# Products of transposed rows that wait for each PSUM bank's low half, in a two-layer encoder kernel

## The chip, the cores and the metric

The kernel runs on one core of a Trainium2 chip. The metric is the device time of one execution in microseconds (us); a median of repeated runs is compared with the median of the kernel before.

## The reference

The reference is an encoder of two layers on 256 tokens of 1024 channels, in float32. Each layer has three sub-layers, each of the form `x + RMSNorm(f(RMSNorm(x)))`:

```python
h = rms_norm(x, mix_pre_g)
y = hybrid_mixer(h, ...)      # h @ w_in; three attention branches; gates; merged @ w_out
x = x + rms_norm(y, mix_post_g)
h = rms_norm(x, mem_pre_g)
y = memory_cross_attention(h, m, wq, wkv, wo)    # (h @ wq), 4 heads over 256 memory rows, o @ wo
x = x + rms_norm(y, mem_post_g)
h = rms_norm(x, ffn_pre_g)
y = swiglu(h, ...) if layer % 2 == 0 else moe_swiglu(h, ...)   # layer 1: top 2 of 8 experts
x = x + rms_norm(y, ffn_post_g)
```

The change is at four products of each layer: `h @ w_in` (its first 1440 columns), `merged @ w_out`, `h @ wq` and `o @ wo`.

## The kernel before

Each engine has its own instruction stream, written out by hand, and the streams meet only at semaphores. Tokens are two tiles of 128 rows (`NT = 2`). For a product, the rows have to stand with the channels on the partitions, so TensorE turns them first: 16 transposes of 128x128 into four PSUM banks (`acc_bank`, banks 4 to 7 in rotation; `c.acc` counts them).

**High and low halves.** Every product is made of three matmuls (`three`, lines 1780 to 1782): high times high, high times low, low times high. So each of the four banks of turned rows is copied out twice. ScalarE writes the high half to `hT_hi` (line 709), and VectorE then subtracts it from the bank, writes the rest to `hT_lo` (line 1123 or 1109), and raises `s_acc_free` by one, which says both that this bank's low half is there and that the bank may be written again. Rows are turned in one of two orders. `split_T_by_tile` (line 1852) takes token tile 0 first (its channel chunks 0 to 3 in the first bank, 4 to 7 in the second), then tile 1 (third and fourth bank). `split_T` with widths (2, 2, 2, 2) (line 1830) puts two channel chunks of both tiles into each bank.

**Weights.** They come from DRAM in units of 128 partitions x up to 1024 numbers (two chunks of 128 channels by 480 or 512 columns in these products). ScalarE splits off the high half of a unit (`act_split`, line 354) and VectorE the low half (`dve_split`, line 359), into a ring of four slots; a slot is free again when TensorE has used its unit (`s_used`). TensorE's `unit` waits for the unit's low half (`s_lo`) and then does 2 chunks x 2 token tiles x 3 = 12 matmuls. A `block` of four units makes 480 or 512 columns for both tiles in two banks; the products here are two blocks (8 units) or, for `w_in`, three. The units of a product are called W0, W1, W2, ... below.

**Order on VectorE around a product.** After the four low halves VectorE splits, at `w_in` and `wq`, unit W1, then does the residual sum of the sub-layer (`residual`, line 1268), and then goes on with W2; at `w_out` it stages a block of memory keys (`staged`, line 1165), multiplies x by the next gain (`residual_gained`, line 1201), and goes on with W2; at `wo` it does the line 1201 multiply (in the first layer after a gain on memory rows, line 1591) and goes on with W3. Both engines split a unit ahead only as far as their hand-written `advance` calls say, and each does its instructions in order: in `linear`, VectorE splits units of the next product before it copies out the last block's result (line 1143).

**TensorE ahead of a product.** `split_ready()` waits until all four low halves are there. At `wq`, and at `w_in` of the second layer, one product of zeros (`turn_over`, line 1803: two passes in the profile) stands between the transposes and that wait; at `w_in` of the first layer there are two. `claim(2)` in `block` waits only for the first two of the four banks, as the block writes these two.

After the last product of layer 1 the experts' weights are loaded by the SP queue (line 411), from the moment when the last unit of `wo` has its low half.

Of the kernel before, what the change touches and what calls it, by code (L numbers as in the profile page):

```python
# [27 lines left out]
W1C, W2C = N1 // 3, N2 // 3  # L28
# [67 lines left out]
def run(work, units=None):  # L96

    for _ in islice(work, units):
        pass
# [35 lines left out]
def build(nc, A):  # L135
# [16 lines left out]
    with ctx:  # L152
        def sb(name, shape, dt=f32):
            return ctx.enter_context(nc.sbuf_tensor(name, shape, dt))

        def sem(name):
            return ctx.enter_context(nc.semaphore(name))
# [10 lines left out]
        hT_hi = sb("hT_hi", [P, 8, SEQ], f32r)  # L168
        hT_lo = sb("hT_lo", [P, 8, SEQ], f32r)
# [103 lines left out]
        s_acc_free = sem("acc_free")  # L273
        s_gexp = sem("gate_tanh_ready")
        s_pt = sem("pt_ready")
        s_pt_copied = sem("pt_copied")
# [45 lines left out]
        def acc_bank(a):  # L322
            return 4 + a % 4
# [4 lines left out]
        def hi_slot(us):  # L328
            return us % UNIT_SLOTS
# [1444 lines left out]
        def _(pe):  # L1774
            T = nc.tensor
            c = Counts()

            def three(out, a_hi, a_lo, b_hi, b_lo, start, stop):

                T.matmul(out, a_hi, b_hi, start=start, stop=False)  # L1780
                T.matmul(out, a_hi, b_lo, start=False, stop=False)  # L1781
                return T.matmul(out, a_lo, b_hi, start=False, stop=stop)  # L1782

            def unit(us, it, nk, w, k0, act, outs, first, last):

                pe.wait_ge(s_lo, it * LOOP_UNITS + (us + 1))
                a_hi, a_lo = act
                for k in range(nk):
                    for a, bk, c0, n in outs:
                        col = k * w + c0  # L1790
                        b_hi = w_hi[:, hi_slot(us), col:col + n]
                        b_lo = w_lo[:, hi_slot(us), col:col + n]
                        ins = three(ps[:, bk, 0:n], a(a_hi, k0 + k), a(a_lo, k0 + k), b_hi, b_lo,
                                    first and k == 0, last and k == nk - 1)
                ins.then_inc(s_used, 1)

            def tok(t):
                return lambda src, k: src[:, k, P * t:P * t + P]

            def turn_over(n, bank=3):  # L1800

                for _ in range(n):
                    T.matmul(ps[:, bank, :], zeros[:, 0:P], zeros[:, :], start=True, stop=True)  # L1803

            def claim(n):

                if c.acc + n > 4:
                    pe.wait_ge(s_acc_free, c.acc + n - 4)

            def block(w, nks, act):  # L1810

                claim(2)
                outs = [(tok(t), acc_bank(c.acc + t), 0, w) for t in range(NT)]
                k0 = 0
                for n, nk in enumerate(nks):
                    unit(c.done, 0, nk, w, k0, act, outs, n == 0, n == len(nks) - 1)
                    c.done += 1
                    k0 += nk
                    if n == len(nks) - 1:
                        c.acc += 2  # L1820
                    yield

            def split_T(src, widths):

                k = 0
                for w in widths:
                    claim(1)
                    for n in range(w * NT):
                        kk, t = k + n // NT, n % NT
                        ins = T.transpose(ps[:, acc_bank(c.acc), P * n:P * n + P], src(t)[:, P * kk:P * kk + P],  # L1830
                                          ident[:, :])
                    ins.then_inc(s_acc, 1)
                    c.acc += 1
                    c.rdy += 1
                    k += w

            def blocks(n, w, nks, act):
                for b in range(n):
                    yield from block(w, nks, act)

            def split_ready():

                pe.wait_ge(s_acc_free, c.acc)

            def split_T_by_tile(src, ready):

                for t in range(NT):
                    ready(t)
                    for k0 in (0, 4):
                        claim(1)  # L1850
                        for n in range(4):
                            ins = T.transpose(ps[:, acc_bank(c.acc), P * n:P * n + P],
                                              src[:, t, P * (k0 + n):P * (k0 + n) + P], ident[:, :])
                        ins.then_inc(s_acc, 1)
                        c.acc += 1
                        c.rdy += 1
# [25 lines left out]
            def fills(n):  # L1882

                for _ in range(n):
                    k, m = c.fill // 4, c.fill % 4
                    if m == 0 and c.kvb:
                        pe.wait_ge(s_kvb, c.kvb)
                    pe.wait_ge(s_mlo, 4 * (k // 4 + 1))
                    unit(c.done, 0, 2, 512, 2 * m, (memT_hi, memT_lo), [(tok(t), t, 0, 512) for t in range(NT)],
                         m == 0, m == 3)  # L1890
                    c.done += 1
                    c.fill += 1
                    if m == 3:
                        c.kvb += 1
# [54 lines left out]
            def gated():  # L1949

                for half in range(2):
                    yield from block(512, (2, 2, 2, 2), (hT_hi, hT_lo))
                    pe.wait_ge(s_outT, 2 * c.branches)
                    yield from block(512, (2, 2), (oT_hi, oT_lo))
# [15 lines left out]
            def gate_up(us, it, step0, j, par, nt, act, half, t0=0):  # L1970

                if half == 0 and j > 0:
                    pe.wait_ge(s_hid, it * 2 + (step0 + j - (0 if nt == 2 else 1)))
                outs = [(tok(t0 + t), 4 + (t if nt == 2 else par), 0, 512) for t in range(nt)]
                for k in range(2):
                    unit(us + k, it, 2, 512, 4 * half + 2 * k, act, outs, half == 0 and k == 0, half == 1 and k == 1)
# [31 lines left out]
            def gained_T(src):  # L2008

                split_T_by_tile(src, lambda t: pe.wait_ge(s_norm, NT * c.pre + t + 1))  # L2010
                c.pre += 1
# [3 lines left out]
            pe.wait_ge(s_ident, 16)  # L2015
            for L in range(DEPTH):
                gained_T(ZU)
                turn_over(2 if L == 0 else 1)
                split_ready()
                w_in = blocks(3, W1C, (2, 2, 2, 2), (hT_hi, hT_lo))  # L2020
                if L == 0:
                    run(w_in, 8)
                    c.pre += 1
# [9 lines left out]
                fills(1)  # L2033
                split_ready()
                run(blocks(2, Q_LORA, (2, 1), (oT_hi, oT_lo)))
                fills(1)
                claim(4)
# [6 lines left out]
                fills(2 if L == 0 else 3)  # L2044
                assert L > 0 or c.acc == KV_BANK
                others = blocks(2, 512, (2, 2, 2, 2), (memT_hi, memT_lo))
                if L == 0:
                    run(others, 2)
# [41 lines left out]
                w_in = blocks(3, W2C, (2, 2, 2, 2), (hT_hi, hT_lo))  # L2090
# [26 lines left out]
                fills(1)  # L2117
                merged = c.acc
                split_T_by_tile(S1, lambda t: pe.wait_ge(s_acc_free, merged - 2 + 2 * t))
                split_ready()  # L2120
                run(blocks(2, 512, (2, 2, 2, 2), (hT_hi, hT_lo)))

                pe.wait_ge(s_kmem, 16 * (L + 1))
                plain_T(lambda t, h: ZU[:, t, 1024 + P * h:1024 + P * h + P], 8, P)
                pe.wait_ge(s_kvb, c.kvb)
                turn_over(1, 0)
                gained_T(ZU)
                pe.wait_ge(s_pt_copied, c.pt)
                turn_over(1)
                split_ready()  # L2130
                run(blocks(2, 512, (2, 2, 2, 2), (hT_hi, hT_lo)))
                for half in range(2):
                    pe.wait_ge(s_acc_free, c.acc - 2 + 2 * half)
                    plain_T(lambda t, h: ZU[:, t, 512 * half + P * h:512 * half + P * h + P], 4, P)
# [10 lines left out]
                attention(4, mem_scores, mem_values, MEM_HD)  # L2145
                pe.wait_ge(s_pv_free, c.pv)
                split_T(lambda t: S1[:, t, :], (2, 2, 2, 2))
                split_ready()
                wo = blocks(2, 512, (2, 2, 2, 2), (hT_hi, hT_lo))
                if L == 0:  # L2150
                    run(wo, 2)
                    pe.wait_ge(s_memg, NT)
# [29 lines left out]
            bk = acc_bank(c.acc)  # L2182
# [10 lines left out]
            bk = acc_bank(c.acc + 1)  # L2193
# [143 lines left out]
```

## Time and profile before

| | us |
|---|---|
| median of 3 runs | 1927.73 (1927.14 to 1930.56) |
| the profiled execution | 1922.38 |
| its span, first to last instruction | 1919.7 |

The span has four parts in order: layer 0's attention sub-layers, its dense channel mixer, layer 1's attention sub-layers, and the experts. The table's first row is the yardstick of the comparison. The rows shown below are from the one profiled execution, so sums of them stand against 1922.38.

### The profile page before, as it was taken

Reading aid. Unit: us, or ns where it says so; the run is one execution under the profiler, and the core shown is the slowest. Engines: PE = TensorE matmul, PEld = TensorE weight load, DVE = VectorE, ACT = ScalarE, POOL = GpSimd, SP = SyncE. Lnnn points to the kernel's source line nnn. Section 1 sums busy time; section 2 is a strip of 40 time slices with the busy share of each in tenths; the row PEclk is TensorE's granted clock in tenths of the full one; section 3 lists DMA queues with packets and bytes.
Section 4 is the critical chain, followed back from the end, with each engine's and each line's share of the span. In section 5 each row is a group of like instructions: output and inputs, shape, how many; then the busy total and the mean of one; then the engine's idle time right before and its main releaser. Section 6 shows DMA issues by size and latency. Waiting matters only on the chain.

```text
span 1919.7 us, 25973 instructions
## 1 busy us (share of the span) xinstructions
PE 1818.1 (95%) x8324; PEld 1445.3 (75%) x8324; DVE 1371.7 (71%) x1718; ACT 1100.8 (57%) x1628; POOL 174.3 (9%) x208
## 2 busy tenths in 40 slices
PE   8999999889999998999999889999999999999997
PEld 6777777767888786777777677777777777777775
DVE  5744676747545675457665678888888888888897
ACT  5454454435444454545444367777777777777775
POOL 2430003201000044000200010000000000000100
PEclk9999999999999998999999989999999999999999
DMA  8555525436555467353443489999999999999994
GB/s 272 188 183 212 176 89 164 163 123 208 176 197 178 146 205 258 108 175 102 140 164 132 145 288 363 363 366 361 361 365 363 363 362 363 365 362 360 359 370 170
DMA packets 309494, 470.55 MB, mean 245 GB/s; under 512 B 15632, under 2 KB 226448, under 8 KB 309424
## 3 DMA queue, kind: packets, MB, share of 16 engines
q1 hardware_dynamic: 296560, 422.84, 64.8%
q0 software_dynamic: 12720, 46.73, 7.0%
q8 instruction: 42, 0.69, 0.1%
q14 instruction: 28, 0.23, 0.0%
q10 hardware_dynamic: 144, 0.07, 0.0%
HBM read 441.79 MB, written 27.79 MB: 245 GB/s over the span
## 4 chain that ended last, share of the span: by engine, by line
PE 81%; DVE 8%; ACT 4%; issue 3%; DMA 2%; POOL 1%; DVEq 0%; ACTq 0%; POOLq 0%; SPq 0%
PE ps L1780 24%; PE ps L1782 23%; PE ps L1781 23%; PE ps L1915 4%; DVE w_lo L359 3%; PE ps L1942 2%; ACT w_hi L354 2%; PE ps L1930 1%; PE ps L1966 1%; PE ps L1865 1%; DVE hT_lo L1123 1%; DMA raw<-in_w_in_dram 1%; DMA raw<-in_mem_wo_dram 1%; PE ps L1803 1%; DMA ZU<-expert_outputs,idx 1%
## 5 line engine op out<-in xcount | busy, mean ns | idle before, releaser
L359 DVE TENSOR_TENSOR w_lo<-raw,w_hi 128x1024 fp32r<-128x1024 f32 (+1 forms) x630 | 749.7, 1226 | 198.0 <-ACT w_hi L354 190.2
L354 ACT ACTIVATE w_hi<-raw 128x1024 fp32r<-128x1024 f32 (+1 forms) x630 | 634.4, 1047 | 253.9 <-PE ps L1782 240.4
L1780 PE MATMUL ps<-w_hi,oT_hi 128*128 128x512 f32 (+1 forms) x840 | 339.6, 404 | 15.7 <-DVE oT_lo L1686 9.8
L1782 PE MATMUL ps<-w_hi,oT_lo 128*128 128x512 f32 (+1 forms) x840 | 328.3, 391 | 0.0
L1781 PE MATMUL ps<-w_lo,oT_hi 128*128 128x512 f32 (+1 forms) x840 | 327.3, 390 | 0.0
L1780 PE MATMUL ps<-w_hi,hT_hi 128*128 128x512 f32 (+1 forms) x752 | 301.0, 400 | 24.9 <-DVE hT_lo L1123 6.8
L1782 PE MATMUL ps<-w_hi,hT_lo 128*128 128x512 f32 (+1 forms) x752 | 294.4, 391 | 0.0
L1781 PE MATMUL ps<-w_lo,hT_hi 128*128 128x512 f32 (+1 forms) x752 | 293.9, 391 | 0.0
L359 DVE TENSOR_TENSOR w_lo<-raw_late,w_hi 128x1024 fp32r<-128x1024 f32 x176 | 207.5, 1221 | 22.8 <-ACT w_hi L354 22.8
L1780 PEld LDWEIGHTS ps<-w_hi,oT_hi 128*128 128x128 f32 x840 | 158.0, 188 | 65.6 <-issue 16.5
L1780 PEld LDWEIGHTS ps<-w_hi,hT_hi 128*128 128x128 f32 x752 | 142.3, 189 | 67.9 <-issue 12.5
L1780 PE MATMUL ps<-w_hi,hidT_hi 128*128 128x512 f32 x440 | 181.3, 412 | 3.5 <-DVE hidT_lo L1414 3.5
L1782 PEld LDWEIGHTS ps<-w_hi,oT_lo 128*128 128x128 f32 x840 | 158.0, 188 | 34.6
L1781 PEld LDWEIGHTS ps<-w_lo,oT_hi 128*128 128x128 f32 x840 | 158.6, 189 | 27.1
L354 ACT ACTIVATE w_hi<-raw_late 128x1024 fp32r<-128x1024 f32 x176 | 175.8, 1049 | 0.0
L1781 PE MATMUL ps<-w_lo,hidT_hi 128*128 128x512 f32 x440 | 173.0, 393 | 0.0
L1782 PE MATMUL ps<-w_hi,hidT_lo 128*128 128x512 f32 x440 | 171.9, 391 | 0.0
L1782 PEld LDWEIGHTS ps<-w_hi,hT_lo 128*128 128x128 f32 x752 | 142.3, 189 | 29.6
L1781 PEld LDWEIGHTS ps<-w_lo,hT_hi 128*128 128x128 f32 x752 | 142.3, 189 | 27.1
L883 ACT ACTIVATE hidT_hi<-ps 128x256 fp32r<-128x256 f32 (+1 forms) x90 | 36.7, 408 | 178.1 <-PE ps L1966 177.9
L743 ACT ACTIVATE Pr<-ps,misc 128x256 f32<-128x256 f32 x144 | 67.1, 472 | 112.0 <-DVE misc L1308 112.0
L1780 PEld LDWEIGHTS ps<-w_hi,hidT_hi 128*128 128x128 f32 x440 | 82.4, 187 | 45.5 <-DVE w_lo L359 28.1
(253 smaller groups left out, 1897.3 us busy)
## 6 DMA issues: line engine op xcount, KB each, us to landing
raw<-in_moe_w_gate_dram SPq DMA_DIRECT2D x128, 512.0 KB, 5.1
raw<-in_moe_w_up_dram SPq DMA_DIRECT2D x128, 512.0 KB, 6.8
raw<-in_moe_w_down_dram SPq DMA_DIRECT2D x96, 512.0 KB, 5.5
raw_late<-in_moe_w_down_dram SPq DMA_DIRECT2D x80, 512.0 KB, 5.2
raw<-in_w_in_dram SPq DMA_DIRECT2D x72, 512.0 KB, 4.6
raw_late<-in_moe_w_gate_dram SPq DMA_DIRECT2D x48, 512.0 KB, 5.7
raw_late<-in_moe_w_up_dram SPq DMA_DIRECT2D x48, 512.0 KB, 7.1
raw<-in_mem_wkv_dram SPq DMA_DIRECT2D x32, 512.0 KB, 4.4
```

Source lines behind the costliest of these rows:

```text
L354: nc.scalar.activation(w_hi[:, hi_slot(us), 0:w], raw_of(us), ACT.Copy).then_inc(s_hi, 1)
L359: nc.vector.tensor_tensor(w_lo[:, hi_slot(us), 0:w], raw_of(us), w_hi[:, hi_slot(us), 0:w].bitcast(f32), ALU.subtract).then_inc(s_lo, 1)
L743: ins = nc.scalar.activation(Pr[:, u % 2, 256 * hh:256 * hh + 256], ps[:, u % 2, 256 * hh:256 * hh + 256], ACT.Exp, bias=nmax[:, u % 4, hh ...
L883: nc.scalar.activation(hidT_hi[:, :, 0:P * nt], ps[:, 6 + par, 0:2 * P * nt].rearrange("p (k t) -> p k t", k=2), ACT.Copy).then_inc(s_hidT ...
L1123: V.tensor_tensor(lo[part], src, hi[part].bitcast(f32), ALU.subtract).then_inc(s_acc_free, 1)
L1780: T.matmul(out, a_hi, b_hi, start=start, stop=False)
L1781: T.matmul(out, a_hi, b_lo, start=False, stop=False)
L1782: return T.matmul(out, a_lo, b_hi, start=False, stop=stop)
L1803: T.matmul(ps[:, bank, :], zeros[:, 0:P], zeros[:, :], start=True, stop=True)
L1865: ins = T.transpose(ps[0:width, 2 + c.pt % 2, P * n:P * n + P], cols(t, hh), ident[:, :])
L1915: ins = T.matmul(ps[:, u % 2, 256 * hh:256 * hh + 256], q, k, start=m == 0, stop=m == len(pairs) - 1)
L1942: ins = T.matmul(ps[:, 3, hd * hh:hd * hh + hd], PT[:, u % 2, 256 * hh + P * kt:256 * hh + P * kt + P], values(v, hh, kt), start=kt == 0, ...
```

## The change

`unit` gets a function `turned(k, o)`, called before the three matmuls of chunk k and token tile o. It waits for exactly the bank that holds that chunk's low half, unless a later one has been waited for already. `by_tile()` is for rows turned tile by tile: tile 0 needs banks 1 and 2, tile 1 banks 3 and 4. `by_chunks()` is for rows turned in pairs of chunks. Only the first block of a product is given the function. `split_ready()` goes at the four products of each layer, and so do the zeros ahead of `wq` and of layer 1's `w_in`, with a wait for bank 3 that stood before those at `wq`. The zeros ahead of layer 0's `w_in` stay, as do `split_ready()` ahead of the low-rank query product and of the channel mixers, and the zeros ahead of the latter.

```diff
-            def unit(us, it, nk, w, k0, act, outs, first, last):
+            def unit(us, it, nk, w, k0, act, outs, first, last, turned=None):
                 pe.wait_ge(s_lo, it * LOOP_UNITS + (us + 1))
                 a_hi, a_lo = act
                 for k in range(nk):
-                    for a, bk, c0, n in outs:
+                    for o, (a, bk, c0, n) in enumerate(outs):
+                        if turned is not None:
+                            turned(k0 + k, o)
...
+            def by_tile():
+                base, seen = c.acc - 4, [0]
+                def turned(k, t):
+                    n = 1 + 2 * t + (k >= 4)
+                    if n > seen[0]:
+                        pe.wait_ge(s_acc_free, base + n)
+                        seen[0] = n
+                return turned
+            def by_chunks():
+                base, seen = c.acc - 4, [0]
+                def turned(k, t):
+                    n = 1 + k // 2
+                    if n > seen[0]:
+                        pe.wait_ge(s_acc_free, base + n)
+                        seen[0] = n
+                return turned
...
-            def blocks(n, w, nks, act):
+            def blocks(n, w, nks, act, turned=None):
                 for b in range(n):
-                    yield from block(w, nks, act)
+                    yield from block(w, nks, act, turned if b == 0 else None)
...
                 gained_T(ZU)
-                turn_over(2 if L == 0 else 1)
-                split_ready()
-                w_in = blocks(3, W1C, (2, 2, 2, 2), (hT_hi, hT_lo))
+                if L == 0:
+                    turn_over(2)
+                w_in = blocks(3, W1C, (2, 2, 2, 2), (hT_hi, hT_lo), by_tile())
...
                 split_T_by_tile(S1, lambda t: pe.wait_ge(s_acc_free, merged - 2 + 2 * t))
-                split_ready()
-                run(blocks(2, 512, (2, 2, 2, 2), (hT_hi, hT_lo)))
+                run(blocks(2, 512, (2, 2, 2, 2), (hT_hi, hT_lo), by_tile()))
...
                 gained_T(ZU)
-                pe.wait_ge(s_pt_copied, c.pt)
-                turn_over(1)
-                split_ready()
-                run(blocks(2, 512, (2, 2, 2, 2), (hT_hi, hT_lo)))
+                run(blocks(2, 512, (2, 2, 2, 2), (hT_hi, hT_lo), by_tile()))
...
                 split_T(lambda t: S1[:, t, :], (2, 2, 2, 2))
-                split_ready()
-                wo = blocks(2, 512, (2, 2, 2, 2), (hT_hi, hT_lo))
+                wo = blocks(2, 512, (2, 2, 2, 2), (hT_hi, hT_lo), by_chunks())
```

## Rows read from the trace of the kernel before

**Rows 1.** The page's chain that ended last, by engine and as shares of the span:

```profile
PE 81%; DVE 8%; ACT 4%; issue 3%; DMA 2%; POOL 1%; DVEq 0%; ACTq 0%; POOLq 0%; SPq 0%
```

**Rows 2.** Timeline, layer 0 `w_out`; columns: start, length, engine, line, operation, idle before:

```profile
338.20 1.91 PE L1852 MATMUL ps<-ident,S 128*128 128x128 f32 x16
...
339.47 2.48 DVE L1123 TENSOR_TENSOR hT_lo<-ps,hT_hi 128x512 fp32r<-128x512 f32 x4 [0.84 <-ACT hT_hi L709]
...
342.00 0.50 PE L1780 MATMUL ps<-w_hi,hT_hi 128*128 128x512 f32 x1 [1.90 <-DVE hT_lo L1123]
...
342.34 0.39 PE L1781 MATMUL ps<-w_lo,hT_hi 128*128 128x512 f32 x1
...
345.57 4.63 DVE L359 TENSOR_TENSOR w_lo<-raw,w_hi 128x1024 fp32r<-128x1024 f32 x4
...
347.60 0.39 PE L1780 MATMUL ps<-w_hi,hT_hi 128*128 128x512 f32 x1
```

**Rows 3.** The tile `hT_lo` from 330 to 430 us: min, median, max ns:

```profile
L1123 DVE TENSOR_TENSOR hT_lo<-ps,hT_hi x8: 681/682/692, 339.5 to 373.8; 128x512 fp32r<-128x512 f32 x8
```

**Rows 4.** Timeline, layer 1 `w_in`, low halves and products:

```profile
667.24 2.48 DVE L1123 TENSOR_TENSOR hT_lo<-ps,hT_hi 128x512 fp32r<-128x512 f32 x4 [3.53 <-ACT hT_hi L709]
...
669.78 0.49 PE L1780 MATMUL ps<-w_hi,hT_hi 128*128 128x480 f32 x1 [1.04 <-DVE hT_lo L1123]
...
673.10 4.43 DVE L359 TENSOR_TENSOR w_lo<-raw,w_hi 128x960 fp32r<-128x960 f32 x4
...
675.06 0.38 PE L1780 MATMUL ps<-w_hi,hT_hi 128*128 128x480 f32 x1
```

**Rows 5.** Timeline, layer 1 `w_out`, first product and start of W2:

```profile
979.99 0.50 PE L1780 MATMUL ps<-w_hi,hT_hi 128*128 128x512 f32 x1 [1.90 <-DVE hT_lo L1123]
...
983.55 4.63 DVE L359 TENSOR_TENSOR w_lo<-raw,w_hi 128x1024 fp32r<-128x1024 f32 x4
...
985.54 0.39 PE L1780 MATMUL ps<-w_hi,hT_hi 128*128 128x512 f32 x1
```

**Rows 6.** Timeline, layer 1 `wq`, first product, W2, ScalarE's last split:

```profile
1012.54 0.50 PE L1780 MATMUL ps<-w_hi,hT_hi 128*128 128x512 f32 x1 [0.97 <-DVE hT_lo L1123]
...
1015.96 4.67 DVE L359 TENSOR_TENSOR w_lo<-raw,w_hi 128x1024 fp32r<-128x1024 f32 x4
...
1018.11 0.39 PE L1780 MATMUL ps<-w_hi,hT_hi 128*128 128x512 f32 x1
...
1031.97 1.06 ACT L354 ACTIVATE w_hi<-raw 128x1024 fp32r<-128x1024 f32 x1 [1.72 <-PE ps L1782]
```

**Rows 7.** Timeline, `wo` of layer 0 and its counterpart in layer 1:

```profile
423.40 2.48 DVE L1109 TENSOR_TENSOR hT_lo<-ps,hT_hi 128x512 fp32r<-128x512 f32 x4 [1.38 <-ACT hT_hi L709]
...
425.93 0.50 PE L1780 MATMUL ps<-w_hi,hT_hi 128*128 128x512 f32 x1 [1.90 <-DVE hT_lo L1109]
...
430.45 2.36 DVE L359 TENSOR_TENSOR w_lo<-raw,w_hi 128x1024 fp32r<-128x1024 f32 x2
...
1061.04 0.50 PE L1780 MATMUL ps<-w_hi,hT_hi 128*128 128x512 f32 x1 [1.90 <-DVE hT_lo L1109]
```

**Rows 8.** Timeline, layer 0 `wq`, the zeros, first product, splitting near its end:

```profile
372.44 1.02 PE L1803 MATMUL ps<-zeros 128*128 128x512 f32 x2
...
374.50 0.50 PE L1780 MATMUL ps<-w_hi,hT_hi 128*128 128x512 f32 x1 [1.04 <-DVE hT_lo L1123]
...
395.81 2.01 ACT L354 ACTIVATE w_hi<-raw 128x1024 fp32r<-128x1024 f32 x2 [3.61 <-DMA raw<-in_mem_wo_dram]
...
398.04 1.40 DVE L1143 TENSOR_SCALAR ZU<-ps,misc 128x512 f32<-128x512 f32 x2
```

**Rows 9.** The chain that ended last, 371 to 405 us: start, length, what:

```profile
383.01 12.78 DMA raw<-in_mem_wo_dram
```

**Rows 10.** Timeline, layer 0 `w_in`, first product:

```profile
15.62 0.45 PE L1780 MATMUL ps<-w_hi,hT_hi 128*128 128x480 f32 x1 [1.34 <-DVE w_lo L359]
```

**Rows 11.** Windows: us, busy us of each engine, granted TensorE clock, DMA share, GB/s:

```profile
400.00:410.00 10.00, 9.03 (x40) 7.11 (x39) 2.22 (x5) 3.71 (x12) 0.00 (x0) 0.83 0.01 3
420.00:425.90 5.90, 3.25 (x22) 2.51 (x21) 3.20 (x6) 2.06 (x4) 0.00 (x0) 1.00 0.00 0
```

**Rows 12.** Timeline, SP queue, first load of the experts' weights:

```profile
1075.02 0.38 SPq L411 DMA_DIRECT2D raw_late<-in_moe_w_gate_dram  x1
```

More of the change, by code:

```diff
@@ L1808, in claim, with block @@
                     pe.wait_ge(s_acc_free, c.acc + n - 4)
-            def block(w, nks, act):
+            def by_tile():
[14 more added lines that the diff above has]
+                return turned
+            def block(w, nks, act, turned=None):
                 claim(2)
@@ L1815, in block @@
                 for n, nk in enumerate(nks):
-                    unit(c.done, 0, nk, w, k0, act, outs, n == 0, n == len(nks) - 1)
+                    unit(c.done, 0, nk, w, k0, act, outs, n == 0, n == len(nks) - 1, turned)
                     c.done += 1
```

## The prediction

> **What bounds the kernel now.** I read the chain that ended last first, then the timeline around each start of a product that the diff touches, then the stretch behind each start up to the next wait of TensorE. The chain lies on TensorE for 81% of the span, on VectorE for 8% [rows 1]. So time is won where TensorE stands still with nothing else to do, and the four starts per layer are such places: between the transposes and the first product TensorE waits for VectorE's four subtractions. In the first layer's `w_out` the transposes take the stretch from 338.20 to 340.11, the four low halves run from 339.47 to 341.95, and the first product starts at 342.00, after 1.90 us of idleness that the profile puts down to `hT_lo` [rows 2]. The two `wo` show the same 1.90 [rows 7], the second layer's `w_out` too [rows 5]. At the second layer's `w_in` and at both `wq` the zeros fill part of that time, and an idle 0.97 to 1.04 us is left [rows 4, 6, 8].
>
> **Taken away: the wait for banks 3 and 4.** One low half takes 0.68 us [rows 3], four back to back 2.48 us [rows 2], so they follow each other at (2.48 - 0.69)/3 = 0.60 us, and the second ends 2 x 0.60 = 1.19 us before the fourth. After the change the first three matmuls need banks 1 and 2 only (that is what `claim` waits for, whatever `turned` says). At `w_out` of layer 0 they start at 340.76 + 0.05 = 340.81, with the 0.05 us from the end of a low half to a product that the trace has now. They last 0.34 + 2 x 0.23 = 0.80 us: the first follow-up comes 0.34 us after the first product, and the next 23 starts lie (347.60 - 342.34)/23 = 0.23 us apart [rows 2]. Tile 1's chunk 0 is then due at 341.61, and bank 3 is ready at 341.36: no second stop. Bank 4 is first needed at chunk 4, after 24 matmuls or 5.6 us, long after 341.95. With `by_chunks` the third bank is needed only at chunk 4. So each start comes 1.19 us earlier.
>
> **Taken away: the zeros.** Of the three pairs of passes, the one at layer 0's `wq` ends at 373.46 [rows 8], and the first product there would now be due at 374.50 - 1.19 = 373.31. Left in, the zeros would cost some 0.15 us per start; left out they cost nothing else unless the clock falls (below). The wait for bank 3 that goes with them waits for a copy that was done well before, so I count it at nothing.
>
> **Added: waits in the stream.** Three per start that can block TensorE's queue, behind which stand all further products. One that is already met costs nothing: the 23 starts at 0.23 us contain two waits for a unit's low half [rows 2]. One that stops TensorE costs the slow first step, 0.34 - 0.23 = 0.11 us. I take nothing for bank 3's wait, with 0.11 at each of seven starts (0.8 us) as the other bound.
>
> **What is late next: W2.** VectorE's order is unchanged, and its work behind the low halves does not hang on TensorE. At layer 0's `w_out` W2's low half is the first of the four that start at 345.57 and is there at 346.80 (one takes 1.23 us), W2 used to begin at 347.60 [rows 2], and would now be due at 340.81 + 5.60 = 346.41. It begins at 346.85 instead and pays the 0.11 us of a restart. Of the 1.19 us, 347.60 - 346.85 - 0.11 = 0.64 us are kept. The same working gives
> - `w_in`, layer 1: 675.06 - (673.10 + 1.16 + 0.05) - 0.11 = 0.64 us [rows 4];
> - `w_out`, layer 1: 985.54 - (983.55 + 1.23 + 0.05) - 0.11 = 0.60 us [rows 5];
> - `wq`, layer 1: 1018.11 - (1015.96 + 1.23 + 0.05) - 0.11 = 0.76 us [rows 6];
> - `wo`, both layers: the full 1.19 us each. Units up to W2 were split before the attention, and W3, the first to come late, is ready at 430.45 + 1.23 = 431.68 in layer 0, while TensorE asks for it 36 matmuls (8.3 us) after 424.74, at 433.0 [rows 7].
>
> W3, W4 and W5 follow W2 on VectorE at about 1.15 us each (4.63 us for four [rows 2]), against 2.7 us that a unit lasts on TensorE, so no further stop comes there.
>
> **Where it is worth nothing.** At layer 0's `w_in` the first product waits for the first unit's low half, not for the rows [rows 10]; that unit is split after all four low halves, so 0. At layer 0's `wq` the end is set elsewhere: ScalarE and VectorE stand in order behind a unit of `wo` that lands at 395.79 (12.78 us after 383.01 [rows 9]), ScalarE's split ends its wait then, and VectorE copies out the last block only at 398.04 [rows 8]. By TensorE alone the 96 products would be done at about 374.50 + 0.34 + 94 x 0.23 + 0.39 = 396.8, so some 1.2 us of waiting are there already. The load's issue hangs on VectorE's splits, which this start does not move. So 0; the gain from `w_out` ahead of it does pass, since the whole chain of low halves moves with it. In layer 1 the same split waits for TensorE and not for a load [rows 6], so its gain passes.
>
> **The sum.** 0.64 + 0.64 + 0.60 + 0.76 + 2 x 1.19 = 5.0 us. Behind `wo` of layer 1, the experts' first load waits for the last low half of `wo` (1075.02 [rows 12]), which waits for a slot that TensorE frees; so loads and products of the experts both move. The profiled execution of 1922.38 would become 1917.4. The median of the runs lies 5.35 us above that execution; taking the same distance, 1927.73 - 5.0 = 1922.7. That is 0.26%, and about 0.2% (3.9 us) is what a measurement of this kernel tells from no change, so the margin is thin. Bounds of the sum: seven starts at 1.19 with no stop at W2 and nothing lost at layer 0's `wq` give 8.3 us; the two `wo` alone, less 0.8 us for waits, give 1.6 us.
>
> **The clock.** The engine can fall to half speed: from 400 to 410 us the mean granted clock is 0.83 [rows 11], that is, some 3.4 us at 1.2 GHz instead of 2.4 GHz after a stretch of waiting, which costs 10 x 0.17 = 1.7 us where TensorE is the bound. From 420 to 425.9 us, with the 1.90 us gap without zeros, it stays at 1.00. After the change the gap is at most 340.81 - 340.11 = 0.70 us, shorter than with the zeros, so I count nothing.
> The Trainium skill (TensorE: Matmul & The Clock Gate, "What's actually happening") says "the default state is throttled, and activity releases the throttle", which speaks against leaving zeros out. By that rule, if the zeros were what kept the clock up, the starts that lose them would run slow. In this trace the gaps without zeros do not show it.
>
> **Rivals.**
> - *The zeros were needed.* The clock falls at the three starts that lose them. At layer 0's `wq` the existing wait hides most; the other two cost 1.7 us each, and 5.0 - 3.4 = 1.6 us are left: 1926.1. For it: the clock does fall at 400 us; against it: the shorter gap [rows 11].
> - *The gain of the starts with a stop at W2 is lost later*, in waits like that of layer 0's `wq`: only the two `wo` pay, 2.4 us, 1925.3. For it: VectorE's and ScalarE's fixed order, one such case in the trace [rows 8, 9]; against it: behind the other starts I found TensorE busy up to the next chain of low halves.
> - *More than forecast.* Loads that land a little earlier or no stop at W2: up to 8.3 us, 1919.4.
> - *Slower.* The earlier, broken start lowers the clock at every start, the four without zeros too: 1.7 us each. From three starts on the gain is gone, and it is slower by over 0.2% from (5.0 + 3.9)/1.7, so six of seven starts; all seven give 1927.73 + 6.9 = 1934.6. Against it: those four have the longer gap now and hold 1.00 [rows 11].
> - *Nothing changes.* The waits for banks 1 and 2 come with the fourth low half. That would need VectorE's four to end together; they end 0.60 us apart [rows 2, 3].
>
> **How the numbers follow.** Forecast (gain 4 to 6.5 us): 0.50. More: 0.08. Zeros needed: 0.12. Lost later: 0.19. Slower: 0.06. Nothing: 0.05. So faster by over 0.2%: 0.58; within 0.2%: 0.36; slower: 0.06. The predicted time is that of the forecast, 1922.7. The range takes in the bounds of the sum (8.3 us: 1919.4) and the rivals up to 1926.1, with a little more for the clock's falls elsewhere, which can move when all that follows starts earlier: 1919.0 to 1927.0. The slower case, the case of nothing and the edge of the others stay out.
>
> **What would show it.** In the new trace the idle before the first product should be about 0.7 us at the `w_out` and `wo` starts, with the first product 1.3 us after the first low half begins, no idle before the fourth matmul, a stop of 0.3 to 0.45 us at W2 for `w_lo` at `w_out`, layer 1's `w_in` and `wq`, none at `wo`; at layer 0's `wq` line 1143 should still start behind the load. A granted clock under 1.00 in the first units would show the zeros' rival. The prediction is wrong if TensorE's stretches between starts get longer by what the starts save, or if the experts' stretch does not begin earlier by about 5 us.

## The result, and the profile after

The changed kernel took 1915.52 us, median of 5 runs (1911.48 to 1916.59), against 1927.73 us (1924.80 to 1932.15, 5 runs) of the kernel before beside it: a ratio of 0.994 with a 95% interval of 0.9916 to 0.9963. It is faster, by 12.2 us where 5.0 were forecast, and 1915.52 lies below the forecast range.

The two profiled executions differ by less: span 1919.7 before, 1914.6 after, 5.1 us. And they differ where the forecast said. This is the timeline of layer 0's `w_out` after the change (start, length, engine, line, operation, idle before; lines below the diff have moved, the transposes from 1852 to 1876):

```profile
338.16 1.91 PE L1876 MATMUL ps<-ident,S 128*128 128x128 f32 x16
...
339.43 2.48 DVE L1123 TENSOR_TENSOR hT_lo<-ps,hT_hi 128x512 fp32r<-128x512 f32 x4 [0.85 <-ACT hT_hi L709]
...
340.77 0.50 PE L1780 MATMUL ps<-w_hi,hT_hi 128*128 128x512 f32 x1 [0.70 <-DVE hT_lo L1123]
341.11 0.39 PE L1781 MATMUL ps<-w_lo,hT_hi 128*128 128x512 f32 x1
...
345.53 4.63 DVE L359 TENSOR_TENSOR w_lo<-raw,w_hi 128x1024 fp32r<-128x1024 f32 x4
...
346.81 0.50 PE L1780 MATMUL ps<-w_hi,hT_hi 128*128 128x512 f32 x1 [0.26 <-DVE w_lo L359]
```

Against [rows 2], the idle time ahead of the first product is 0.70 us instead of 1.90, and the product starts 1.34 us behind the first low half instead of 2.53. VectorE's splits start where they started, so W2 now stops TensorE for 0.26 us; with the 0.11 us that the restart costs, 8.76 us lie between the first transpose and the full pace of W2, against 9.40 before: the 0.64 us of the forecast. The other starts, same columns (layer 0's `wo`; `w_in`, `w_out` and `wq` of layer 1, each with its stop at W2; layer 1's `wo`; no stop follows at the two `wo`), and the experts' first load, which moved 4.81 us [rows 12]:

```profile
421.42 0.50 PE L1780 MATMUL ps<-w_hi,hT_hi 128*128 128x512 f32 x1 [0.70 <-DVE hT_lo L1109]
...
665.71 0.48 PE L1780 MATMUL ps<-w_hi,hT_hi 128*128 128x480 f32 x1 [0.70 <-DVE hT_lo L1123]
...
671.43 0.48 PE L1780 MATMUL ps<-w_hi,hT_hi 128*128 128x480 f32 x1 [0.24 <-DVE w_lo L359]
...
976.70 0.50 PE L1780 MATMUL ps<-w_hi,hT_hi 128*128 128x512 f32 x1 [0.70 <-DVE hT_lo L1123]
...
982.74 0.50 PE L1780 MATMUL ps<-w_hi,hT_hi 128*128 128x512 f32 x1 [0.32 <-DVE w_lo L359]
...
1008.40 0.50 PE L1780 MATMUL ps<-w_hi,hT_hi 128*128 128x512 f32 x1 [0.53 <-DVE hT_lo L1123]
...
1014.35 0.50 PE L1780 MATMUL ps<-w_hi,hT_hi 128*128 128x512 f32 x1 [0.21 <-DVE w_lo L359]
...
1056.21 0.50 PE L1780 MATMUL ps<-w_hi,hT_hi 128*128 128x512 f32 x1 [0.70 <-DVE hT_lo L1109]
...
1070.21 0.38 SPq L411 DMA_DIRECT2D raw_late<-in_moe_w_gate_dram  x1
```

At layer 0's `wq` the end is still set by the load of `wo`'s weights, as in [rows 8, 9]: ScalarE waits for it and VectorE's line 1143 follows.

```profile
394.17 1.06 ACT L354 ACTIVATE w_hi<-raw 128x1024 fp32r<-128x1024 f32 x1 [3.14 <-DMA raw<-in_mem_wo_dram]
...
396.40 1.41 DVE L1143 TENSOR_SCALAR ZU<-ps,misc 128x512 f32<-128x512 f32 x2
```

The chain that ended last has kept its shares against [rows 1]:

```profile
PE 82%; DVE 9%; ACT 4%; issue 3%; DMA 1%; POOL 0%; DVEq 0%; ACTq 0%; POOLq 0%; SPq 0%
```

The agreement of 5.1 us with the forecast 5.0 is in part luck. On the way the two traces are 4.51 us apart at layer 0's `wo` (425.93 and 421.42), where 0.64 + 1.19 = 1.83 us were due, and 3.29 us apart at layer 1's `w_out` (979.99 and 976.70), where 3.66 were due. In the trace after, the load that layer 0's `wq` waits for took 1.18 us less, and the 16 score products behind it took 3.69 us instead of 5.38, as the clock did not fall there; falls at other places gave that back.

So one pair of traces shows about the forecast 5 us, and pairs of medians show twice that. One number ahead of the prediction bears on this: the execution profiled before took 1922.38 us, less than each of the three runs shown with it (1927.14 to 1930.56).

### The profile page after: what moved, and what is told of

The parts are those of the page before. It is cut to its first block, busy times and chain, and to the rows that moved or that the text cites. A ratio compares the mean times of both kernels' runs of the same rounds, so it can differ in the third digit from the quotient of the medians.

```text
span 1914.6 us, 25967 instructions
## 1 busy us (share of the span) xinstructions
PE 1817.4 (95%) x8318; PEld 1444.4 (75%) x8318; DVE 1371.5 (72%) x1718; ACT 1100.9 (57%) x1628; POOL 174.4 (9%) x208
## 4 chain that ended last, share of the span: by engine, by line
PE 82%; DVE 9%; ACT 4%; issue 3%; DMA 1%; POOL 0%; DVEq 0%; ACTq 0%; POOLq 0%; SPq 0%
PE ps L1780 25%; PE ps L1782 23%; PE ps L1781 23%; PE ps L1939 4%; DVE w_lo L359 3%; PE ps L1966 2%; ACT w_hi L354 2%; PE ps L1954 1%; PE ps L1990 1%; PE ps L1889 1%; DMA raw<-in_w_in_dram 1%; DVE hT_lo L1123 1%; DMA raw<-in_mem_wo_dram 1%; DVE x L1268 1%; PE ps L1805 1%
```

## The experiments

Two theories were put against each other. **Theory S** (the starts): the change is worth what the starts show, 5 to 6 us, and the rest of the 12.2 is scatter of TensorE's clock between executions. **Theory K** (the clock): the longer idle time ahead of the products also makes the clock fall in many executions, and the change takes those falls away as well. Each run below carries the mean granted clock of its executions. Within one kernel's runs time goes with it: over the 204 timed runs of all kernels, 0.001 less clock came with 1.7 us more (a slope of 1692 us per 1.0, standard error 65). All medians stand against the kernel before on the same chip; over all jobs that kernel gave 1926.24 us (84 runs, 1919 to 1936), mean clock 0.981.

**e1, the kernel before once more** (no edit).

> The kernel before, unchanged. Theory S (the starts): the change is worth the 5 to 6 us that the two traces show, and the rest of the 12.2 us between the medians is scatter of the clock's falls from one execution to the next. Then this kernel's runs lie between 1920 and 1932 us, each run's time goes with its mean granted clock (0.001 of clock is about 1.9 us), and its median is within 0.2% of that of the kernel before. Theory K (the clock): the longer waits of the kernel before make the clock fall more often, and the change takes these falls away. Then its runs' clocks are systematically below the 0.983 to 0.986 of the changed kernel, about 0.980, and its trace has more falls, at or just behind the seven starts.

1926.60 us (12 runs), ratio 1.0005 (0.9987 to 1.0024), mean clock 0.981; single runs lie between 1921.65 and 1932.73. Its profiled execution is another one than that of [rows 2, 5, 7, 11]: span 1929.1, clock 0.978. At layer 0's `wo`, with the same 1.90 us of idle time, the products begin at full pace (0.34 us to the second) and then go on at 0.43 us apart, until a pace of 0.24 us is back 4.0 us after the start. Timeline, same columns:

```profile
426.49 0.50 PE L1780 MATMUL ps<-w_hi,hT_hi 128*128 128x512 f32 x1 [1.90 <-DVE hT_lo L1109]
426.83 0.58 PE L1781 MATMUL ps<-w_lo,hT_hi 128*128 128x512 f32 x1
...
428.06 0.63 PE L1781 MATMUL ps<-w_lo,hT_hi 128*128 128x512 f32 x1
428.49 0.63 PE L1782 MATMUL ps<-w_hi,hT_lo 128*128 128x512 f32 x1
...
430.48 0.40 PE L1781 MATMUL ps<-w_lo,hT_hi 128*128 128x512 f32 x1
430.72 0.40 PE L1782 MATMUL ps<-w_hi,hT_lo 128*128 128x512 f32 x1
```

The windows of the 3 us from the first product on, at layer 0 `w_out`, layer 0 `wo` and layer 1 `w_out` (busy time of PE, PEld, DVE, ACT, POOL with the number of instructions, then the granted clock, DMA share, GB/s):

```profile
340.05:343.05 3.00, 3.00 (x10) 2.47 (x11) 3.00 (x4) 0.00 (x0) 0.72 (x1) 0.75 0.07 25
426.49:429.49 3.00, 3.00 (x8) 2.38 (x9) 3.00 (x3) 0.00 (x0) 0.00 (x0) 0.56 0.00 0
985.96:988.96 3.00, 3.00 (x9) 2.33 (x10) 3.00 (x4) 0.00 (x0) 0.80 (x1) 0.62 0.06 19
```

Three starts lost clock that held 1.00 in the execution profiled first. There, the windows at the same three starts read:

```profile
342.00:345.00 3.00, 3.00 (x13) 2.48 (x14) 3.00 (x4) 0.00 (x0) 0.72 (x1) 1.00 0.07 25
425.93:428.93 3.00, 3.00 (x13) 2.50 (x14) 3.00 (x3) 0.00 (x0) 0.00 (x0) 1.00 0.00 0
979.99:982.99 3.00, 3.00 (x13) 2.53 (x14) 3.00 (x4) 0.00 (x0) 0.80 (x1) 1.00 0.06 19
```

A trace of one execution was no measure of this kernel's clock. And the fall shows only behind the gap: in e1 the last 2 us ahead of the `wo` product at 426.49, the gap itself, read 1.00 too, as did [rows 11] up to 425.90.

```profile
424.49:426.49 2.00, 0.11 (x1) 0.00 (x0) 2.00 (x5) 0.90 (x2) 0.00 (x0) 1.00 0.00 0
```

The changed kernel's windows at the same starts (the two layer 0 starts and layer 1 `w_out`) read:

```profile
340.77:343.77 3.00, 3.00 (x13) 2.47 (x14) 3.00 (x5) 1.04 (x2) 0.24 (x1) 1.00 0.02 5
421.42:424.42 3.00, 3.00 (x13) 2.46 (x14) 3.00 (x4) 0.09 (x1) 0.00 (x0) 1.00 0.00 0
976.70:979.70 3.00, 3.00 (x13) 2.52 (x14) 3.00 (x5) 1.04 (x2) 0.24 (x1) 1.00 0.02 5
```

**e2, bank by bank with the zeros kept; e3, only the zeros out; e4, bank by bank at `wo` alone.** In short, with one place of each edit:

```diff
# e2: the change, but split_ready() alone goes; the zeros stay
                 turn_over(2 if L == 0 else 1)
-                split_ready()
...
# e3: split_ready() stays everywhere, the zeros go
-                turn_over(2 if L == 0 else 1)
+                if L == 0:
+                    turn_over(2)
                 split_ready()
...
# e4
                 split_T(lambda t: S1[:, t, :], (2, 2, 2, 2))
-                split_ready()
-                wo = blocks(2, 512, (2, 2, 2, 2), (hT_hi, hT_lo))
+                wo = blocks(2, 512, (2, 2, 2, 2), (hT_hi, hT_lo), by_chunks())
```

> The waits by bank, but the zeros ahead of both wq and of layer 1's w_in are kept. Theory S: the zeros end about 0.15 us after the second low half, so these three starts lose at most 0.15 us each and all of that at W2, where they have to wait anyway: 0 to 0.3 us slower than the changed kernel, a gain of about 5 us on the kernel before. Theory K: if the zeros hold the clock up, more falls without them; with them the time is 2 to 5 us below that of the changed kernel.

> Only the zeros are left out; the products wait for all four banks as before. Theory S: the first products start when the fourth low half is there, as before, so 0 us, within 0.2%. Theory K, or the rival that the zeros were needed: the idle gap at these three starts grows from 1.0 to 1.9 us, the clock falls there, up to 1.7 us slower at each, 3 to 5 us in all.

> Only the two wo products wait bank by bank; the rest as before. Theory S: 1.19 us at each of the two, 2.4 us in all, no stop at W2, W3 or later. Theory K: the same 2.4 us and, where the clock falls less often behind a shorter gap, up to 3.4 us more.

e2: 1919.39 us, ratio 0.9963 (0.9949 to 0.9976), clock 0.982. e3: 1923.94 us, 0.9987 (0.9968 to 1.0005), clock 0.981: not told from no change. e4: 1921.48 us, 0.9977 (0.9961 to 0.9994), clock 0.982. By the ratios e2 gains 7.1 us (4.6 to 9.8), so the waits carry most of the gain; what leaving out the zeros adds is not told from nothing. The two `wo` are worth 4.4 us by the ratio (1.2 to 7.5), against 2.4 forecast; both theories could still claim that. Theory K missed twice here: e2 was not faster than the changed kernel, and e3 not 3 to 5 us slower than the kernel before, though its three gaps without zeros grew to 1.84 to 1.90 us. In e3's trace `w_in` of layer 1 has lost its zeros and kept its four waits, so it idles 1.90 us instead of 1.04, and the clock behind it was 0.71; behind its two `wq` it was 1.00:

```profile
667.90:670.90 3.00, 3.00 (x10) 2.57 (x11) 3.00 (x3) 2.27 (x3) 0.00 (x0) 0.71 0.00 0
```

**e5, the changed kernel again** (no edit).

> The changed kernel once more, twelve runs beside runs of the kernel before. Theory S (the starts): the change is worth the 5 to 6 us that the two traces show at the starts, and the other half of the first comparison's 12.2 us was scatter of clock falls; then 1925.6 - 5 to 6 = about 1920 us, and a mean granted clock like that of before, 0.981. Theory K (the clock): the shorter gaps also keep the clock up; then the clock stands at 0.983 to 0.984 again, the median at 1915 to 1917 us, and no fall begins at the starts of w_in, w_out, wq or wo.

1918.37 us (8 runs), ratio 0.9946 (0.9926 to 0.9965), clock 0.983. All 13 runs of the changed kernel: median 1916.47 us, mean clock 0.9832, against 1926.24 us and 0.9808 before. In its trace the granted clock was 1.00 behind the starts of `w_in` in layer 1, both `w_out` and both `wo`. The higher clock is there again; at 1.7 us per 0.001 it is 4.1 of the 10.6 us between the two means (1926.5 and 1915.9), and 6.5 us are left for the starts. Of the first comparison's 12.2 us, then, some 1.6 were scatter.

**e6, zeros in the idle time of the kernel before.** Nothing can start sooner here: all four waits stay, and only one product of zeros is put ahead of them at both `w_out` and both `wo`.

```diff
                 split_T_by_tile(S1, lambda t: pe.wait_ge(s_acc_free, merged - 2 + 2 * t))
+                pe.wait_ge(s_pt_copied, c.pt)
+                pe.wait_ge(s_pv_free, c.pv)
+                turn_over(1)
                 split_ready()
...
                 split_T(lambda t: S1[:, t, :], (2, 2, 2, 2))
+                turn_over(1)
                 split_ready()
```

> The kernel before with all its waits for four banks, and one product of zeros put into the idle 1.90 us ahead of the first product at both w_out and both wo; no product can start sooner. Theory S: no change, 1925.6 us give or take 1, clock 0.981. Theory K: the clock no longer falls at these four starts; in the runs where it did, up to four falls of 1.7 us are saved, the clock rises by 0.001 to 0.0025, and the time by the slope of the runs so far (0.001 of clock for 1.73 us) comes to 1921 to 1924 us.

1919.56 us (12 runs), ratio 0.9965 (0.9951 to 0.9979), clock 0.983. Timeline of its layer 0 `w_out`:

```profile
340.01 2.48 DVE L1123 TENSOR_TENSOR hT_lo<-ps,hT_hi 128x512 fp32r<-128x512 f32 x4 [0.84 <-ACT hT_hi L709]
340.50 1.02 PE L1803 MATMUL ps<-zeros 128*128 128x512 f32 x2
...
342.55 0.50 PE L1780 MATMUL ps<-w_hi,hT_hi 128*128 128x512 f32 x1 [1.03 <-DVE hT_lo L1123]
```

The first product stands 2.54 us behind the first low half, as in [rows 2] (2.53), and yet the kernel is 6.7 us faster (4.0 to 9.4). Theory S has no place for that. In its trace the products behind these gaps run at full clock; the two `w_out`:

```profile
342.55:345.55 3.00, 3.00 (x13) 2.51 (x14) 3.00 (x4) 0.00 (x0) 0.73 (x1) 1.00 0.07 26
985.54:988.54 3.00, 3.00 (x13) 2.52 (x14) 3.00 (x4) 0.00 (x0) 0.80 (x1) 1.00 0.03 12
```

This traced execution was the slowest of the twelve (1927.36 us, clock 0.980) without a fall at any of the four starts: falls at other places can make as much.

The Trainium skill (TensorE: Matmul & The Clock Gate, "What's actually happening") says that activity releases the throttle; this pair of kernels agrees, with a mean clock of 0.981 before and 0.983 in e6.

**e7, all but `wo`** (the change, with `split_ready()` put back at `wo`).

> The change without its part at wo: bank by bank at w_in, w_out and wq, zeros out, but wo still waits for all four banks. Theory S: the forecast's terms of these starts, 0.64 + 0.64 + 0.60 + 0.76 = 2.6 us, so 1923 us, at the clock of before. Theory K: the two falls at the starts of w_out go as well, those at wo stay; 1920 to 1922 us, clock about 0.982.

1919.43 us (12 runs), ratio 0.9968 (0.9954 to 0.9981), clock 0.982. Theory S's 2.6 us lie outside the interval, which is 3.7 to 8.9 us. With e4 the parts add up: 6.2 and 4.4 us make 10.6, and the whole change gave 10.4 (e5) and 11.6 by its two ratios.

**e8, the third unit split early.** On top of the change, VectorE splits W2 directly behind the low halves, so that the stops at W2 should go.

```diff
# layer 1 w_in and wq
-                advance(c.done + 2)
+                advance(c.done + 3)
                 residual(S1, N_POST, s_res)
# w_out
                 transposed_by_tile()
+                advance(c.done + 3)
                 staged((3, 7)[L])
```

> The changed kernel, and VectorE splits the third unit of weights directly behind the four low halves at w_out, layer 1 w_in and wq, ahead of the residual and the rows' other work. Both theories: the stops of 0.21 to 0.32 us ahead of the third unit (five starts, 1.3 us together) go, since the split then ends about 3 us before the product needs it; 1.0 to 1.3 us below the changed kernel at equal clock. By Theory K the clock also stays at 0.983 or above, about 1914 us; by Theory S about 1919.

1914.36 us (6 runs), ratio 0.9937 (0.9917 to 0.9957), clock 0.983; span of its trace 1911.0. The split now runs before lines 1165 and 1201, and none of the five starts shows a stop at W2 any more:

```profile
339.57 0.50 PE L1781 MATMUL ps<-w_hi,hT_hi 128*128 128x512 f32 x1 [0.70 <-DVE hT_lo L1123]
340.63 1.21 DVE L359 TENSOR_TENSOR w_lo<-raw,w_hi 128x1024 fp32r<-128x1024 f32 x1
341.76 1.40 DVE L1165 TENSOR_SCALAR raw<-ps,misc 128x512 f32<-128x512 f32 x2
...
343.08 2.35 DVE L1201 TENSOR_TENSOR ZU<-x,gains 128x1024 f32<-128x1024 f32 x2
```

Its median is Theory K's figure (1914, against 1919). Its ratio and that of e5 overlap, so the 1.0 to 1.3 us that both theories gave the early split are not shown by the times.

**e9, e10, e11: zeros at two other places** where the clock fell in the traces so far, on top of e8: six ahead of MLA's transposes in layer 1, two ahead of the picking of the first experts' rows, and both.

```diff
# e9, layer 1
+                    pe.wait_ge(s_pt_copied, c.pt)
+                    turn_over(6)
                 rows_ready()
# e10
+            turn_over(2)
             pe.wait_ge(s_rounds, 1)
```

> The kernel of the run before it with the third unit split early, and six products of zeros in layer 1 ahead of the transposes of MLA's rows, where TensorE idles 7.18 us and all traces show the clock at half around it (10.2 us of it in the trace of the changed kernel, with 5.2 us of TensorE's work in them). Theory K: the same lever as at the starts; the clock stays up, 32 transposes that took 6.82 us take 4.5 to 5 (ScalarE's eight copies of 0.59 us pace them then), so 2 to 3 us below 1914.4: 1911.5 to 1912.5 us, clock about 0.985. Theory S, or zeros that don't hold the clock: no change, 1914.4 us, or up to 1 us more if the zeros delay the transposes.

> The kernel with the third unit split early, and two products of zeros behind the router's five small products, ahead of the wait for the number of rounds: TensorE idles 3.77 us there, and the 32 products that pick the first experts' rows then took 6.9 us at half clock in the trace of the changed kernel, as did the first expert's first products. Theory K: the clock stays up for them, 3.4 us from the picking and up to 2 us from the first gate and up products: 1909.5 to 1912 us. Theory S, or zeros too few to hold the clock: 1914.4 us.

> Both fills together on top of the kernel with the third unit split early. Theory K: the two gains add, 5 to 8 us below 1914.4, so 1906.5 to 1909.5 us, clock 0.986 to 0.987. Theory S: 1914.4 us.

1916.54, 1913.40 and 1916.37 us (6 runs each), ratios 0.9947 (0.9928 to 0.9967), 0.9926 (0.9906 to 0.9946) and 0.9936 (0.9912 to 0.9961): none is told from e8. In e9 the clock did stay up, from 0.76 in e8's trace to 1.00 in e9's over the same stretch:

```profile
724.00:745.00 21.00, 12.86 (x61) 9.77 (x60) 11.86 (x24) 7.51 (x15) 16.00 (x20) 0.76 0.59 199
```

```profile
724.00:745.00 21.00, 17.59 (x82) 11.87 (x81) 12.90 (x26) 8.46 (x15) 16.69 (x20) 1.00 0.56 188
```

Timeline of e9, the first two of four groups of eight transposes:

```profile
733.71 1.08 PE L1890 MATMUL ps<-ident,ZU 128*96 128x128 f32 x8 [2.00 <-DVE ZU L1501]
735.03 1.13 PE L1890 MATMUL ps<-ident,ZU 128*96 128x128 f32 x8 [0.25 <-ACT qT L726]
```

But each eight now wait for ScalarE's copy (0.25 us in the second row), so all 32 take 5.1 us (733.71 to 738.82) where e8 took 6.8 (733.05 to 739.83). The scores behind them start at 739.59 instead of 740.60, but this lead is gone at the next branch's scores (777.57 against 777.40), as the clock in between was lower than in e8: 0.59 against 0.72 over 772 to 778 us. In e10's trace, the slowest of its six executions, the picking still ran mostly at half clock (0.57 over its 6.6 us), although it had been 1.00 over the zeros and the 1.66 us of idle time that two of them leave; it fell 0.9 us into the picking:

```profile
1095.00:1099.40 4.40, 2.77 (x13) 1.46 (x12) 4.06 (x17) 0.43 (x1) 0.00 (x0) 1.00 0.00 0
1099.40:1106.00 6.60, 6.27 (x32) 6.08 (x32) 2.81 (x5) 3.12 (x4) 5.59 (x5) 0.57 0.70 245
```

Theory K's figures (1906.5 to 1912.5 us) were missed in all three. The mean clocks were 0.983, 0.985 and 0.985, the last two above e8's, without a gain in time that can be told from e8: a clock that is bought with zeros need not be worth what the slope says.

**e12, longer gaps, and e13 to e15, more executions.** e12 is the kernel before with the opposite edit to e6; e13 and e14 are the kernel before, e15 is e6, one execution each.

```diff
# e12
                 split_T_by_tile(S1, lambda t: pe.wait_ge(s_acc_free, merged - 2 + 2 * t))
                 split_ready()
+                pe.wait_ge(s_kvb, c.kvb)
...
                 if L == 0:
+                    pe.wait_ge(s_memg, NT)
                     run(wo, 2)
```

> The kernel before with longer gaps instead of shorter ones: at both w_out the first product also waits for the copy of the memory products out of the banks (L1165, 1.31 us behind the last low half), at layer 0 wo for the multiplication of the memory rows (L1591, 2.3 us); the gaps grow from 1.90 to 3.2, 3.2 and 4.2 us. Theory S: the later starts alone, 4.2 to 4.9 us above before (the lower figure if the later stops at wo take some back), about 1930.5 to 1931.3 us at the clock of before, 0.981. Theory K: the clock falls at most of these three starts in the trace, and the mean clock is 0.001 to 0.002 lower; 1932 to 1935 us.

> The kernel before, one more execution with its trace. So far its products behind a gap of 1.90 us (both w_out, both wo) have begun at half clock, or fallen to it within 2 us, at 5 of 16 such starts in the traces of kernels that still wait for four banks, and at 0 of 24 starts with a gap of 0.70 us or with zeros in it. Theory K: one or two of the four starts again; Theory S: none, the falls lie elsewhere.

> As the run before it, one more execution of the kernel before. Theory K: one or two of the four starts with a fall; Theory S: none.

> The kernel before with one product of zeros in each of the four gaps, one more execution with its trace. Theory K: no fall at the four starts; Theory S: falls as in the kernel before.

e12: 1934.76 us (8 runs), ratio 1.0039 (1.0018 to 1.0060), that is 7.5 us slower (3.5 to 11.6), clock 0.979. The later starts alone make 4.2 to 4.9; the lower clock, 0.0023 against before, makes 3.9 by the slope. The interval holds Theory S's figure too, so it is the trace that speaks: the clock fell at all three longer gaps (3.26, 4.21 and 3.26 us of idle time).

```profile
342.62:345.62 3.00, 3.00 (x8) 2.36 (x9) 2.97 (x3) 0.00 (x0) 0.73 (x1) 0.58 0.46 172
428.22:431.22 3.00, 3.00 (x8) 2.34 (x9) 2.97 (x3) 0.00 (x0) 0.00 (x0) 0.53 0.00 0
988.79:991.79 3.00, 3.00 (x8) 2.37 (x9) 2.97 (x3) 0.00 (x0) 0.80 (x1) 0.53 0.47 172
```

The single times are 1923.53 (e13), 1931.60 (e14) and 1920.54 us (e15). e13's trace (span 1920.8, clock 0.983) is like the one profiled first: 1.00 at all four starts. e14's (span 1928.8, clock 0.978) is like that of e1, with a fall at the same three starts:

```profile
340.20:343.20 3.00, 3.00 (x9) 2.41 (x10) 3.00 (x4) 0.00 (x0) 0.73 (x1) 0.69 0.07 25
426.54:429.54 3.00, 3.00 (x7) 2.42 (x8) 3.00 (x3) 0.00 (x0) 0.00 (x0) 0.52 0.00 0
985.71:988.71 3.00, 3.00 (x9) 2.35 (x10) 3.00 (x4) 0.00 (x0) 0.80 (x1) 0.62 0.06 19
```

Counted over all traces, at the `w_out` and `wo` starts, by whether the 3 us from the first product on had a granted clock under 1.00:

| idle time ahead of the first product | starts | with a fall |
|---|---|---|
| 3.26 to 4.21 us (e12) | 3 | 3 |
| 1.90 us (before, e1, e13, e14, e3; e4's `w_out`, e7's `wo`; e12's last) | 25 | 8 |
| 1.04 us, behind zeros (e6, e15) | 8 | 0 |
| 0.70 us (after, e2, e5, e8 to e11; e4's `wo`, e7's `w_out`) | 32 | 0 |

All eight lie at the `w_out` of either layer or the `wo` of layer 0; the `wo` of layer 1 never lost its clock at 1.90 us. And they come together: three in e1, the same three in e14, two in e4, none in the five other executions of that row. The 16 starts of the kernel before itself had six.

## Why the prediction was wrong

**Right: the starts and their places.** The 1.19 us per start, the stop at W2 (0.21 to 0.32 us seen, somewhat below the 0.3 to 0.45 named), none at the third of the four banks, none at `wo`, and layer 0's `wq` set by its load. The sum, 5.0 us, is close to the difference of the two traces' spans, 5.1, in part by luck, as said above.

**Wrong: "The clock. [...] so I count nothing."** The step argued that the clock held 1.00 through the 1.90 us gap in the trace of before, and that a shorter gap is no worse. The second half holds. The first was read from one execution, and from a window that ends at 425.90, where the products begin; e1's window up to its products reads 1.00 as well, and 0.56 behind. Over the four traced executions of the same kernel the clock fell behind that very gap in 6 of 16 starts, all six in two of the other executions (8 of 25 with the other kernels that keep the gap), at a cost of 1.6 us each (at e1's `wo`, eight products at 0.43 us instead of 0.23). So the term was put at nothing and measured 4.1 us by the mean clocks, some 2 us of which the falls counted at these starts explain. With the gap of 0.70 us the falls at these starts are gone, 0 of 32. e6 shows the effect without any earlier start: 6.7 us (4.0 to 9.4). e12 shows the opposite: three longer gaps, three falls.

**Wrong with it: "taking the same distance"** from the profiled execution to the median. That execution (1922.38) was one without falls at the starts; the median (1927.73) held both sorts. e13 and e14 are one of each, 8 us apart; three falls of 1.6 us make 4.8 of it, the rest lies at other places. The distance of 5.35 us was partly the cost that the change removes, and carrying it over unchanged added it to the forecast.

**The size of the starts.** At equal clock the whole change is worth 6.5 us (e5), `wo` alone 2.9 (e4) and the rest 3.9 (e7), worked out from the mean times and clocks by the slope; the forecast had 5.0, 2.4 and 2.6. About 1 us of the two parts is not theirs. Device time less span was 1.5 to 1.9 us in every run of e4 and e7 (and of e2, e6, e9 and e11), while the kernel before had 1.6 to 1.9 us in 39 of its 84 runs and 2.6 to 4.4 in the others, 2.5 on average; no run shows why. By spans alone (a slope of 1733 us per 1.0) the three figures are 6.1, 2.0 and 3.1 us, each give or take 0.9 us (95%). So the two parts agree with their terms, the whole came out slightly above its sum, and the bound of 8.3 us holds them. The rest, 4.1 us, goes with the clock.

**The rivals.** "The zeros were needed" is not borne out: at layer 1's `w_in`, without zeros and with the gap of 0.70 us, the clock held 1.00 in the changed kernel's two traces, and the ratios of e2 and e5 overlap. In the long gap the clock held in all eight starts with zeros (e6, e15); of e3's three without them it fell at `w_in` alone. At `wq` the clock was under 1.00 at some starts with zeros (0.65 over 371 to 377 us in e2) and without (0.71 over 369 to 375 us in e5), in falls that had begun ahead of it (0.78 over 365 to 371 us in e2, 0.58 over 365 to 369 us in e5), so `wq` tells nothing on them. "Lost later" fell with e7: the starts other than `wo` keep their gain. "More than forecast" came nearest in size, for another reason than the loads it named. "Slower" and "nothing" fell.

**What stays open.** e6's clock accounts for 3.9 of its 6.7 us by the slope; about 1 us more is time outside the span, as above (its mean span is 4.9 us shorter), and the rest may be scatter. The slope is one between executions of a kernel; e10 and e11 warn that it need not hold for zeros, so the 3.9 us are an estimate. 8 falls in 25 starts make 1.3 per execution, some 2 us, less than the 4 us of higher clock; executions with falls at the starts also show more falls elsewhere, and whether those follow from the starts was not tried. What decides, behind the same 1.90 us, between a fall and none is not shown either; as falls come together in an execution, the 0 of 8 behind zeros stand for two executions only.

## What to carry to other kernels

A short wait of TensorE can cost more than its length: what follows it may run at half clock, and whether it does can change from execution to execution. So compare the profiled execution's time with the median of the runs before adding up its rows; if it is faster than all of them, ask which falls of the clock it happened to miss, and take a second trace. Read the clock behind the wait and not only up to its end. Zeros in the idle time paid in e6, ahead of long runs of products, and brought no time that could be told in e9, where copies set the pace behind them.

## What had not been expected of the hardware

Idle time of 1.90 us was enough for the clock to fall behind it in a third of the starts, 0.70 us in none of 32, and 3.26 us or more in all three. Executions of one unchanged kernel had mean granted clocks from 0.977 to 0.985, and 1919 to 1936 us with them; on one chip alone 0.979 to 0.985, and 1920 to 1932 us. The load of `wo`'s weights for layer 0 took 11.60 us in the first trace of the changed kernel, 12.61 in e5 and 12.78 in [rows 9], so 1.18 of the 1.64 us by which line 1143 starts earlier in that trace are the load's.
